# The recurrence's U copied and negated on ScalarE, ahead of the exponentials, in place of VectorE

## The chip, the cores and the metric

The program runs on one core of one Trainium2 chip. The metric is the time of one execution on the device, in microseconds (us); lower is better. A core has a matrix engine (TensorE, PE in the rows, with its weight loads as PEld), VectorE (DVE), ScalarE (ACT), GpSimd (POOL) and SyncE (SP), each with its own list of instructions in a fixed order. Engines wait for each other through semaphores.

## What is computed

Two layers of a backbone over 256 context and 256 latent tokens, model width 1024. Each layer has a mixer (a bidirectional RWKV-7 recurrence, windowed attention, gates), then a feed-forward part: dense in layer 0, 8 experts in layer 1. The change lies in the recurrence, 8 heads of 64, run over the tokens in both directions:

```python
def step(S, inp):
    r_t, w_t, k_t, v_t, kk_t, a_t = inp
    s_kk = jnp.einsum('dbhij,dbhj->dbhi', S, kk_t)
    S = S * w_t[..., None, :] - s_kk[..., None] * (kk_t * a_t)[..., None, :] + v_t[..., None] * k_t[..., None, :]
    return S, (jnp.einsum('dbhij,dbhj->dbhi', S, r_t) if emit else None)
```

## The kernel before

The order of each engine's work is written out by hand, one long function per engine; `need(signal, name)` is a wait for the instruction that was marked with that name, and each engine's completed instructions count up that engine's signal.

**Jobs.** The recurrence of a layer is cut into 8 jobs, one after the other: 4 pairs of heads (b) by two halves of the tokens (q = 0 is the context, q = 1 the latents). A job that has to give output tokens "emits": all 8 in layer 0, only those with q = 1 in layer 1. While a job runs, the engines also prepare the next one (`nxt` in the code) and finish the output of the one before (`prev`). Of the 16 jobs 14 have a next job in their layer.

**Inside a job.** 256 tokens are 4 chunks of 64. A first part computes the inverse matrices N of all chunks in 5 levels. The second part, here called the serial part, goes through the chunks c = 0 to 3 in order, for the two directions d = 0 and 1 side by side (d = 1 takes the chunks from the end). The state S of 128x64 goes from chunk to chunk. In each chunk:

- TensorE: R = products with S and V, into PSUM; ScalarE copies R to SBUF (`j_R`, line 1427).
- TensorE: U = N times R, into PSUM; VectorE copies U with factor -1 to SBUF (`j_Un`, line 1868).
- TensorE: the state product with `j_Un`, and, if the job emits, output products; VectorE multiplies the state by the chunk's decay and writes S (`j_S`, line 1873).

So R copy, U copy and S copy follow each other with one round of TensorE between any two. Each is a pair of instructions, one per direction.

**Work for the next job among the chunks.** On ScalarE, in chunk 0 after the copy of R: the 128x512 copy of `j_Bt`, then `decays(nxt)`, two exponentials of 128x512 that give P and Q of the next job. In chunk 2 after the copy of R: `load_table(ACT.Sqrt, 0)`, which is a table load and one activation of 128x1 that calls it up. On GpSimd: `by_decay(nxt)` (from line 2117 on), which needs P and then Q: a product with P (L2120), in a job whose successor emits a second one (L2122), then the first half of B (L2128), then the same again for the other direction. On TensorE: `gram_b(nxt, d, chunks)` multiplies B of direction d; its first piece stands at the end of chunk 1, that is ahead of the R products of chunk 2. Its wait is for `("B", nxt, d)` of GpSimd. On VectorE in chunk 2, after S: `first_mask(nxt, 0)` (L1773) and `both_masks(nxt, 0)` (L1780); then the copy of U of chunk 3, then `first_mask(nxt, 1)`, S of chunk 3 and `both_masks(nxt, 1)`.

All ScalarE copies and functions go through one helper, `af`, so they show as line 1174; all matmuls show as line 542.

Of the kernel before, what the change touches and what calls it, by code (L numbers as in the profile page):

```python
# [152 lines left out]
def build(nc, a, out, x_mid, vf_mid, book):  # L153
# [3 lines left out]
    ALU = mybir.AluOpType  # L157
    ACT = mybir.ActivationFunctionType
    AX = mybir.AxisListType
    ctx = ExitStack()  # L160
    with ctx:
# [47 lines left out]
        bank = [psum[:, 512 * i:512 * i + 512] for i in range(8)]  # L209
# [4 lines left out]
        pe_done = Signal(sem("pe_done"), "pe", book)  # L214
        act_done = Signal(sem("act_done"), "act", book)
        dve_done = Signal(sem("dve_done"), "dve", book)
# [218 lines left out]
        j_S, j_R, j_Un = (j3(n, 2) for n in ("S", "Rs", "Un"))  # L435
# [96 lines left out]
        def _(pe):  # L532
            seen = {}

            def need(sig, *key):
                n = sig.count(*key)
                if seen.get(sig.name, 0) < n:
                    seen[sig.name] = n
                    pe.wait_ge(sig.sem, n)
# [66 lines left out]
            for l in range(L):  # L606
# [199 lines left out]
                for jn, prev, nxt in layer_jobs(l):  # L806
# [114 lines left out]
                    for c in range(NCH):  # L921
                        chunk = [c, NCH - 1 - c]
                        for d in range(2):
                            if c:
                                need(dve_done, "state", *jn, c - 1, d)
                            pe_done.done(pair(bank[3 * d][:, 0:64], j_kr[:, 4 * d + chunk[d], 0, :], j_S[:, d, :], dst=1, start=False), "R", *jn, c, d)
                        for d in range(2):
                            st = bank[3 * d + 1][:, 0:64]
                            pair(st, id2, j_S[:, d, :], stop=False)
                            pair(st, j_Kt[:, 4 * d + chunk[d], :], j_Vt[:, chunk[d], :], start=False, stop=False)  # L930
                        if nxt is not None and c >= 2:
                            gram_b(nxt, c - 2, *((2,) if c == 2 else (1,)))
                        for d in range(2):
                            need(act_done, "R", *jn, c, d)
                            if c == 0:
                                need(dve_done, "n", *jn, 5, d)
                            pe_done.done(pair(bank[3 * d][:, 64:128], j_N[:, 4 * d + chunk[d], :], j_R[:, d, :], src=1), "U", *jn, c, d)
                        if emit:
                            for d in range(2):
                                s = 4 * d + chunk[d]  # L940
                                yb = bank[2][:, 64 * chunk[d]:64 * chunk[d] + 64]
                                pair(yb, j_S[:, d, :], j_kr[:, s, 1, :], start=(c == 0 and d == 0), stop=False, skip_group_check=True)
                                pair(yb, j_Vt[:, chunk[d], :], j_LQ[:, s, 1, :], start=False, stop=False, skip_group_check=True)
                        if c == 0:
                            need(act_done, "tok_b", *jn)
                        if nxt is not None and c >= 2:
                            gram_b(nxt, c - 2, *((3,) if c == 2 else (2,)))
                        for d in range(2):
                            need(dve_done, "U", *jn, c, d)
                            pe_done.done(pair(bank[3 * d + 1][:, 0:64], j_Bt[:, 4 * d + chunk[d], :], j_Un[:, d, :], start=False), "state", *jn, c, d)  # L950
                            if emit:
                                ins = pair(bank[2][:, 64 * chunk[d]:64 * chunk[d] + 64], j_Un[:, d, :], j_Q[:, 4 * d + chunk[d], :], start=False,
                                           stop=(c == NCH - 1 and d == 1), skip_group_check=True)
                                pe_done.done(ins, "y", *jn, c, d)
                            if c < NCH - 1:
                                from_values(c + 1, d)
                        if nxt is not None and c >= 1:
                            gram_b(nxt, c > 1, *((0, 1), (0,), (3,))[c - 1])
# [205 lines left out]
        def _(act):  # L1164
# [57 lines left out]
            for l in range(L):  # L1222
# [92 lines left out]
                def decays(jn):  # L1315
                    need(dve_done, "cum", *jn)
                    i4 = j_L.rearrange("p d (c t) -> p d c t", c=NCH)
                    af(jj_P[turn(jn)], i4, ACT.Exp, "P", *jn, scale=DECAY)
                    af(j_Q, j_L, ACT.Exp, "Q", *jn, scale=-DECAY)
# [65 lines left out]
                for jn, prev, nxt in layer_jobs(l):  # L1385
# [37 lines left out]
                    for c in range(NCH):  # L1423
                        for d in range(2):
                            need(pe_done, "R", *jn, c, d)
                            af(j_R[:, d, :], bank[3 * d][:, 0:64], ACT.Copy, "R", *jn, c, d)
                        if c == 0:
                            need(pe_done, "tok_b", *jn)
                            af(j_Bt, bank[6][:, :].rearrange("p (a b) -> p a b", b=64), ACT.Copy, "tok_b", *jn)
                            if nxt is not None:  # L1430
                                decays(nxt)
                        if c == 2 and nxt is not None:
                            load_table(ACT.Sqrt, 0)
                    if emits(jn):
# [151 lines left out]
        def _(dve):  # L1586
            seen = {}

            def need(sig, *key):
                n = sig.count(*key)  # L1590
                if seen.get(sig.name, 0) < n:
                    seen[sig.name] = n
                    dve.wait_ge(sig.sem, n)

            def dv(ins, *key, hold=True):

                dve_done.done(ins, *key)
                if hold:
                    dve.wait_ge(dve_done.sem, dve_done.n)
# [52 lines left out]
            for l in range(L):  # L1652
# [171 lines left out]
                for jn, prev, nxt in layer_jobs(l):  # L1824
# [38 lines left out]
                            if prev_emit:  # L1863
                                y_gate(prev, bank[7][:, 0:256])
                    for c in range(NCH):
                        for d in range(2):
                            need(pe_done, "U", *jn, c, d)
                            dv(ts(j_Un[:, d, :], bank[3 * d][:, 64:128], -1.0, None, ALU.mult), "U", *jn, c, d, hold=False)
                        if c == NCH - 1 and nxt is not None:
                            first_mask(nxt, 1)  # L1870
                        for d in range(2):
                            need(pe_done, "state", *jn, c, d)
                            dv(ts(j_S[:, d, :], bank[3 * d + 1][:, 0:64], chunk_decay(jn, d, c if d == 0 else NCH - 1 - c), None, ALU.mult),
                               "state", *jn, c, d, hold=c == NCH - 1)
                        if nxt is not None:
                            if c == 2:
                                first_mask(nxt, 0)
                                both_masks(nxt, 0)
                            elif c == 3:
                                both_masks(nxt, 1)  # L1880
# [400 lines left out]
```

## Time and profile before

| what | value |
|---|---|
| median of 3 runs | 2674.0 us (2670.83 to 2674.46) |
| the profiled execution: its time | 2663.91 us |
| its span, first to last instruction | 2662.0 us |
| mean granted TensorE clock | 0.971 of full speed |
| PE busy in the span | 93% |
| DVE / ACT / POOL busy in the span | 33% / 28% / 16% |
| the 8 jobs of layer 0 | within 280 to 508 us |
| the 8 jobs of layer 1 | within 1310 to 1550 us |

The profile comes from one execution, the times from others; the profiled one is 10.1 us below the median. Matmuls of 64x64 overlap, and the trace gives each a modelled end, so a PE that reads as busy in the recurrence can still be one that waits between short bursts.

### The profile page before, as it was taken

Reading aid. Unit: us, or ns where it says so; the run is one execution under the profiler, and the core shown is the slowest. Engines: PE = TensorE matmul, PEld = TensorE weight load, DVE = VectorE, ACT = ScalarE, POOL = GpSimd, SP = SyncE. Lnnn points to the kernel's source line nnn. Section 1 sums busy time; section 2 is a strip of 40 time slices with the busy share of each in tenths; the row PEclk is TensorE's granted clock in tenths of the full one; section 3 lists DMA queues with packets and bytes.
Section 4 is the critical chain, followed back from the end, with each engine's and each line's share of the span. In section 5 each row is a group of like instructions: output and inputs, shape, how many; then the busy total and the mean of one; then the engine's idle time right before and its main releaser. Section 6 shows DMA issues by size and latency. Waiting matters only on the chain.

```text
span 2662.0 us, 71081 instructions
## 1 busy us (share of the span) xinstructions
PE 2464.0 (93%) x33050; PEld 1659.0 (62%) x33050; DVE 869.0 (33%) x1829; ACT 737.4 (28%) x1460; POOL 414.6 (16%) x421
## 2 busy tenths in 40 slices
PE   5987999999899999978788898899999999999998
PEld 3765888766677777766587788444535354444535
DVE  5375666523522222157666545200000000000000
ACT  3335555412322223252565533100000000000000
POOL 2321555200000003452245500000000000000000
PEclk8997999999999999999899999799999999999999
DMA  7432000032244442331000033798999999999995
GB/s 328 158 136 79 5 4 4 30 123 95 82 169 179 158 170 87 111 146 48 17 5 4 5 131 116 287 370 353 376 364 390 362 391 360 373 364 366 377 363 209
DMA packets 41689, 512.08 MB, mean 192 GB/s; under 512 B 4784, under 2 KB 6192, under 8 KB 6448
## 3 DMA queue, kind: packets, MB, share of 16 engines
q1 hardware_dynamic: 39632, 492.96, 47.2%
q10 hardware_dynamic: 1296, 12.46, 1.2%
q8 instruction: 260, 4.26, 0.6%
q0 software_dynamic: 464, 2.10, 0.2%
q14 instruction: 37, 0.30, 0.0%
HBM read 503.31 MB, written 4.19 MB: 191 GB/s over the span
## 4 chain that ended last, share of the span: by engine, by line
PE 86%; DVE 8%; ACT 3%; issue 2%; DMA 1%; POOL 0%; DVEq 0%; SPq 0%; ACTq 0%
PE psum L542 84%; ACT work L1174 2%; DMA ring<-in_w_mod 1%; PE psum L1097 1%; DVE rstd L1699 1%; DVE hbuf L1636 1%; ACT L1174 1%; PE psum L683 1%; DVE work L1790 1%; DVE small L1717 0%; DVE proj L1692 0%; DVE work L1780 0%; DVE work L1746 0%; DVE work L1700 0%; DVE work L1845 0%
## 5 line engine op out<-in xcount | busy, mean ns | idle before, releaser
L542 PE MATMUL psum<-work 64*64 64x64 f32 (+5 forms) x12596 | 483.7, 240 | 73.2 <-ACT work L1174 16.9
L542 PEld LDWEIGHTS psum<-work 64*64 64x64 f32 (+4 forms) x12596 | 412.1, 139 | 131.9 <-issue 56.8
L542 PE MATMUL psum<-ring,work 128*32 128x512 f32 (+2 forms) x5568 | 453.2, 482 | 0.0
L542 PE MATMUL psum<-moe_ring,work 128*32 128x256 f32 (+2 forms) x5952 | 432.7, 448 | 0.0
L1174 ACT ACTIVATE work<-psum 128x256 f32<-128x256 f32 (+2 forms) x548 | 214.5, 412 | 705.3 <-PE psum L542 682.5
L542 PEld LDWEIGHTS psum<-ring,work 128*32 128x32 f32 x5568 | 178.4, 110 | 255.5 <-issue 208.9
L542 PEld LDWEIGHTS psum<-moe_ring,work 128*32 128x32 f32 x5952 | 191.8, 110 | 230.0 <-issue 162.7
L542 PE MATMUL psum<-in_h,in_w 128*128 128x512 f32 (+1 forms) x960 | 213.5, 381 | 21.6 <-DVE in_h L1650 10.8
L542 PE MATMUL psum<-gu_h_hi,gu_w 128*128 128x512 f32 x704 | 220.3, 394 | 12.4 <-ACT gu_h_hi L1174 10.5
L542 PEld LDWEIGHTS psum<-in_h,in_w 128*128 128x128 f32 x960 | 170.2, 195 | 60.7 <-issue 14.4
L2064 DVE TENSOR_TENSOR work<-psum,work 128x512 f32<-128x512 f32 (+1 forms) x48 | 27.0, 617 | 463.5 <-PE psum L542 463.5
L2053 DVE SCALAR_TENSOR_TENSOR work<-psum,modt,work 128x256 f32<-128x256 f32 x72 | 29.0, 476 | 435.5 <-PE psum L542 435.5
L542 PEld LDWEIGHTS psum<-gu_h_hi,gu_w 128*128 128x128 f32 x704 | 131.4, 189 | 51.1 <-ACT gu_h_hi L1174 11.3
L2161 POOL TENSOR_TENSOR ring_lo<-ring,dn_w 128x1024 fp32r<-128x1024 f32 (+1 forms) x24 | 56.2, 2343 | 576.3 <-ACT dn_w L1174 576.3
L542 PE MATMUL psum<-gu_h_lo,gu_w 128*128 128x512 f32 x352 | 137.5, 391 | 0.0
L542 PE MATMUL psum<-mo_h_hi,mo_w 128*128 128x512 f32 (+1 forms) x512 | 130.0, 345 | 0.0
L542 PE MATMUL psum<-work,co 64*64 64x64 f32 (+3 forms) x1294 | 109.7, 270 | 21.5 <-DVE work L1700 14.9
L2098 POOL TENSOR_TENSOR in_w<-ring,in_w 128x1024 fp32r<-128x1024 f32 x40 | 98.4, 2463 | 182.3 <-ACT in_w L1174 182.1
L1563 ACT ACTIVATE work<-psum 128x512 f32<-128x512 f32 (+1 forms) x48 | 22.6, 545 | 314.2 <-PE psum L1097 314.2
L2144 POOL TENSOR_TENSOR work<-work,co 128x256 f32<-128x256 f32 x160 | 101.6, 661 | 33.6 <-DVE work L1780 33.4
L1633 DVE TENSOR_TENSOR mo_w<-ring,mo_w 128x1024 fp32r<-128x1024 f32 x48 | 58.5, 1223 | 122.5 <-ACT mo_w L1174 122.4
L542 PEld LDWEIGHTS psum<-mo_h_hi,mo_w 128*128 128x128 f32 x512 | 88.5, 190 | 13.7 <-issue 3.6
(205 smaller groups left out, 2923.6 us busy)
## 6 DMA issues: line engine op xcount, KB each, us to landing
ring<-in_w_exp SPq DMA_DIRECT2D x56, 2048.0 KB, 11.4
moe_ring<-in_w_exp SPq DMA_DIRECT2D x56, 1536.0 KB, 8.2
moe_ring<-in_w_exp SPq DMA_DIRECT2D x40, 2048.0 KB, 11.1
ring<-in_w_exp SPq DMA_DIRECT2D x40, 1536.0 KB, 7.7
ring<-in_w_mod SPq DMA_DIRECT2D x24, 2048.0 KB, 8.2
ring<-in_w_mrg SPq DMA_DIRECT2D x16, 1536.0 KB, 6.7
ring<-in_w_gu SPq DMA_DIRECT2D x11, 2048.0 KB, 8.1
ring<-in_w_in SPq DMA_DIRECT2D x10, 2048.0 KB, 8.5
```

The costliest lines, as they stand in the source:

```text
L542: return pe.matmul(o_, lhsT, rhs, start=start, stop=stop, **kw)
L683: ins = pe.transpose(bank[2 + hh][:, 128 * kb:128 * kb + 128], probs(u)[:, hh, 128 * kb:128 * kb + 128], ident)
L1097: ins = pe.transpose(bank[3 + g][:, P * b:P * b + P], m_hid[:, g, P * b:P * b + P], ident)
L1174: act_done.done(act.activation(o_, i_, f, **kw), *key)
L1633: dv(tt(lo, raw_block(stage, l, i), hi.bitcast(f32), ALU.subtract), "wlo", stage, l, i, hold=False)
L1636: dv(tt(h3[:, k, :], x3[:, k, :], rstd[:, :], ALU.mult), "xr", stage, l, k)
L1699: dv(dve.reciprocal(rstd[:, at_], rstd[:, at_]))
L2053: ins = dve.scalar_tensor_tensor(x3[:, n, CTX:T], bank[3 + s][:, 256 * b:256 * b + 256], modv[:, 40 + n, 0:1], x3[:, n, CTX:T], ALU.mult, ...
L2064: ins = dve.tensor_tensor(m_hid[:, g, 0:EW[part]], bank[3 + g][:, 0:EW[part]], m_sil[:, g, 0:EW[part]], ALU.mult)
L2098: pool_done.done(pool.tensor_tensor(lo, raw_block("in", l, i), hi.bitcast(f32), ALU.subtract), "wlo", "in", l, i)
L2144: pool_done.done(pool.tensor_tensor(j_Um[:, lv, 4 * d:4 * d + 4, :], j_U[:, 4 * d:4 * d + 4, :], level[:, 2 * lv + d, :].unsqueeze(1).to_b ...
L2161: pool_done.done(pool.tensor_tensor(lo, raw, hi.bitcast(f32), ALU.subtract), "dnlo", n, p)
```

## The change

In chunk c ScalarE, instead of VectorE, copies U with the factor -1, right behind the copy of R (in chunk 0 behind the copy of `j_Bt`). The exponentials of the next job and the table load, which stood ahead of the place, now stand behind it. TensorE waits for ScalarE's signal where it waited for VectorE's.

```diff
@@ TensorE, in each chunk @@
                         for d in range(2):
-                            need(dve_done, "U", *jn, c, d)
+                            need(act_done, "U", *jn, c, d)
                             pe_done.done(pair(bank[3 * d + 1][:, 0:64], j_Bt[:, 4 * d + chunk[d], :], j_Un[:, d, :], start=False), "state", *jn, c, d)
@@ ScalarE, in each chunk, behind the copy of R @@
                         if c == 0:
                             need(pe_done, "tok_b", *jn)
                             af(j_Bt, bank[6][:, :].rearrange("p (a b) -> p a b", b=64), ACT.Copy, "tok_b", *jn)
-                            if nxt is not None:
-                                decays(nxt)
+                        for d in range(2):
+                            need(pe_done, "U", *jn, c, d)
+                            af(j_Un[:, d, :], bank[3 * d][:, 64:128], ACT.Copy, "U", *jn, c, d, scale=-1.0)
+                        if c == 0 and nxt is not None:
+                            decays(nxt)
                         if c == 2 and nxt is not None:
                             load_table(ACT.Sqrt, 0)
@@ VectorE, in each chunk @@
-                        for d in range(2):
-                            need(pe_done, "U", *jn, c, d)
-                            dv(ts(j_Un[:, d, :], bank[3 * d][:, 64:128], -1.0, None, ALU.mult), "U", *jn, c, d, hold=False)
                         if c == NCH - 1 and nxt is not None:
                             first_mask(nxt, 1)
```

ScalarE in the serial part of a job, before. The first row is the pair of R copies of chunk 0, then come the copy of `j_Bt` and the two exponentials, then the R copies of chunks 1 and 2 (four), the table load with its activation, and the R copies of chunk 3:

```order
L1174 ACTIVATE work<-psum 128x64 x2
L1174 ACTIVATE work<-psum 128x512
L1174 ACTIVATE work<-work 128x8x64
L1174 ACTIVATE work<-work 128x512
L1174 ACTIVATE work<-psum 128x64 x4
L1174 ACT_TABLE_LOAD
L1174 ACTIVATE small<-small 128x1
L1174 ACTIVATE work<-psum 128x64 x2
```

The same place with the change:

```order
L1174 ACTIVATE work<-psum 128x64 x2
L1174 ACTIVATE work<-psum 128x512
L1174 ACTIVATE work<-psum 128x64 x2
L1174 ACTIVATE work<-work 128x8x64
L1174 ACTIVATE work<-work 128x512
L1174 ACTIVATE work<-psum 128x64 x8
L1174 ACT_TABLE_LOAD
L1174 ACTIVATE small<-small 128x1
L1174 ACTIVATE work<-psum 128x64 x4
```

Two U copies stand ahead of the exponentials, the pair of U copies of chunk 2 stands ahead of the table load, and the pair of chunk 3 behind it.

VectorE in the serial part, before (L1868 is U, L1873 is S, L1773 and L1780 are the masks of the next job):

```order
L1868 TENSOR_SCALAR work<-psum 128x64 x2
L1873 TENSOR_SCALAR work<-psum,work 128x64 x2
L1773 TENSOR_TENSOR work<-psum,co 128x256
L1780 TENSOR_TENSOR work<-psum,co 128x4x2x64
L1868 TENSOR_SCALAR work<-psum 128x64 x2
L1773 TENSOR_TENSOR work<-psum,co 128x256
L1873 TENSOR_SCALAR work<-psum,work 128x64 x2
L1780 TENSOR_TENSOR work<-psum,co 128x4x2x64
```

The same place with the change (the masks are now lines 1776 and 1783):

```order
L1873 TENSOR_SCALAR work<-psum,work 128x64 x6
L1776 TENSOR_TENSOR work<-psum,co 128x256
L1783 TENSOR_TENSOR work<-psum,co 128x4x2x64
L1776 TENSOR_TENSOR work<-psum,co 128x256
L1873 TENSOR_SCALAR work<-psum,work 128x64 x2
L1783 TENSOR_TENSOR work<-psum,co 128x4x2x64
```

The U copy of chunk 3 stood behind the two masks and is gone from this list. TensorE's and GpSimd's own instructions and their order stay as they were.

## Rows read from the trace of the kernel before

**Rows 1.** The page, busy time of each engine over the span

```profile
PE 2464.0 (93%) x33050; PEld 1659.0 (62%) x33050; DVE 869.0 (33%) x1829; ACT 737.4 (28%) x1460; POOL 414.6 (16%) x421
```

**Rows 2.** The page, chain that ended last, by engine

```profile
PE 86%; DVE 8%; ACT 3%; issue 2%; DMA 1%; POOL 0%; DVEq 0%; SPq 0%; ACTq 0%
```

**Rows 3.** Busy time by stretch: jobs of layer 0, of layer 1

```profile
280.00:508.00 228.00, 207.73 (x7290) 186.80 (x7287) 142.88 (x411) 124.68 (x297) 117.53 (x161) 1.00 0.02 4
1310.00:1550.00 240.00, 209.78 (x7367) 186.30 (x7367) 145.40 (x428) 130.21 (x307) 119.58 (x161) 0.97 0.02 4
```

**Rows 4.** Groups by form: the copies of S, U (DVE), R (ACT)

```profile
L1873 DVE TENSOR_SCALAR work<-psum,work 128x64 f32<-128x64 f32 x128 | 33.5, 282 | 19.2 <-PE psum L542 18.7
...
L1868 DVE TENSOR_SCALAR work<-psum 128x64 f32<-128x64 f32 x128 | 24.7, 221 | 48.0 <-PE psum L542 46.6
```

```profile
L1174 ACT ACTIVATE work<-psum 128x64 f32<-128x64 f32 x128 | 25.6, 222 | 60.3 <-PE psum L542 60.0
```

**Rows 5.** Timeline of ACT, a job of layer 1 (start us, us)

```profile
1396.66 0.83 ACT L1174 ACTIVATE work<-psum 128x64 f32<-128x64 f32 x3 [0.68 <-PE psum L542]
1397.37 1.15 ACT L1174 ACTIVATE work<-work 128x512 f32<-128x512 f32 x2
1398.86 0.41 ACT L1174 ACTIVATE work<-psum 128x64 f32<-128x64 f32 x2 [0.34 <-PE psum L542]
1401.00 0.34 ACT L1174 ACTIVATE work<-psum 128x64 f32<-128x64 f32 x2 [1.73 <-PE psum L542]
1401.36 1.28 ACT L1174 ACT_TABLE_LOAD   x1
1402.65 0.20 ACT L1174 ACTIVATE small<-small 128x1 f32<-128x1 f32 x1
1403.08 0.41 ACT L1174 ACTIVATE work<-psum 128x64 f32<-128x64 f32 x2 [0.23 <-PE psum L542]
```

**Rows 6.** Timeline of DVE, the same job

```profile
1397.40 0.35 DVE L1868 TENSOR_SCALAR work<-psum 128x64 f32<-128x64 f32 x2 [0.39 <-PE psum L542]
1398.14 0.48 DVE L1873 TENSOR_SCALAR work<-psum,work 128x64 f32<-128x64 f32 x2 [0.39 <-PE psum L542]
1399.52 0.42 DVE L1868 TENSOR_SCALAR work<-psum 128x64 f32<-128x64 f32 x2 [0.90 <-PE psum L542]
1400.18 0.48 DVE L1873 TENSOR_SCALAR work<-psum,work 128x64 f32<-128x64 f32 x2 [0.24 <-PE psum L542]
1401.71 0.36 DVE L1868 TENSOR_SCALAR work<-psum 128x64 f32<-128x64 f32 x2 [1.05 <-PE psum L542]
...
1403.09 0.68 DVE L1780 TENSOR_TENSOR work<-psum,co 128x512 f32<-128x512 f32 x1
1403.89 0.36 DVE L1868 TENSOR_SCALAR work<-psum 128x64 f32<-128x64 f32 x2
```

**Rows 7.** Timeline of POOL, the same job

```profile
1398.08 0.68 POOL L2120 TENSOR_TENSOR work<-work 128x256 f32<-128x256 f32 x1 [2.81 <-ACT work L1174]
1398.72 0.69 POOL L2122 TENSOR_TENSOR work<-proj,work 128x256 f32<-128x256 f32 x1
1399.49 0.72 POOL L2128 TENSOR_TENSOR work<-work 128x256 f32<-128x256 f32 x1
```

**Rows 8.** Timeline of PEld, window 1400.24 to 1400.32: first load of `gram_b`

```profile
1400.27 0.14 PEld L542 LDWEIGHTS psum<-work 64*64 64x64 f32 x2
```

**Rows 9.** Timeline of ACT, a job of layer 0

```profile
382.44 0.35 ACT L1174 ACTIVATE work<-psum 128x64 f32<-128x64 f32 x2 [1.74 <-PE psum L542]
...
385.03 0.46 ACT L1174 ACTIVATE work<-psum 128x64 f32<-128x64 f32 x2 [0.72 <-PE psum L542]
```

**Rows 10.** Timeline of DVE, the same job of layer 0

```profile
383.19 0.36 DVE L1868 TENSOR_SCALAR work<-psum 128x64 f32<-128x64 f32 x2 [1.05 <-PE psum L542]
...
385.88 0.35 DVE L1868 TENSOR_SCALAR work<-psum 128x64 f32<-128x64 f32 x2
```

## The prediction, written before the changed kernel was run

> **What bounds the kernel now.** I read the page first: TensorE is busy for 93% of the span and VectorE for 33% [rows 1], and the chain that ended last is 86% TensorE, 8% VectorE, 3% ScalarE [rows 2]. That view says that relieving VectorE by itself is worth nothing. But the change lies in two stretches, the jobs of layer 0 and of layer 1, 228 and 240 us [rows 3], and there the averages mislead: TensorE reads as busy, while the row times show a chain. So the next view is the timeline of ScalarE and VectorE in one job. In chunk 1 the copies follow each other with nothing in between but one round of TensorE: R at 1398.86, U at 1399.52, S at 1400.18 [rows 5, 6]. In every pair the copy starts on an engine that had been idle and was released by a matmul. The serial part of a job is thus a chain R, U, S, and a delay of any of its copies delays the job, unless TensorE had something else to do at that moment. There are 4 chunks in 16 jobs, 64 links of each kind, and the groups have 128 instructions each [rows 4].
>
> **The copy itself costs nothing either way.** Removed are 128 copies on VectorE of 221 ns, added 128 of the same form on ScalarE; the row for the form there is the copy of R, 222 ns [rows 4]. That leaves the handing over. R to U is ScalarE, TensorE, VectorE and takes 0.66 us (1398.86 to 1399.52). U to S is VectorE, TensorE, VectorE and takes 0.66 (1399.52 to 1400.18). S to R is VectorE, TensorE, ScalarE and takes 0.72 (1398.14 to 1398.86), of which the longer copy, 282 instead of 221 ns, is 0.06: again 0.66 [rows 4 to 6]. Neither engine is released, or releases, faster than the other. I take 0 for the 64 links. The reading is good to 0.02 us, which gives a bound of about 1.3 us on either side.
>
> **What stands ahead of U on ScalarE: chunk 0.** The copy of `j_Bt` ends its turn when the exponentials start, at 1397.37 [rows 5] (the three copies of that row are the two of R and this one). U was ready for VectorE at 1397.40 [rows 6]. So ScalarE is free just in time, and U costs 0 there; the cover is 0.03 us thin.
>
> **What now stands behind U: the exponentials.** Two copies of 64 columns start 0.12 us apart (0.34 for the pair less 0.22 for one, rows 4, 5). The exponentials start at 1397.40 + 0.24 = 1397.64 instead of 1397.37, 0.27 later. They take 1.15, so they end at 1398.79, and R of chunk 1 comes at 1398.86 [rows 5]: not delayed, with 0.07 us to spare.
>
> GpSimd is. It starts when P is there, at 1398.08, and runs two products of 0.68 and 0.69, then the first B, which starts at 1399.49 and takes 0.72, so it ends at 1400.21 [rows 7]; TensorE's first weight load of `gram_b` is at 1400.27 [rows 8], 0.06 behind. TensorE was waiting for it. As `gram_b` stands ahead of the R products of chunk 2, the 0.27 goes on to R, U and S in full here. This holds in the 4 jobs of layer 1 that do not emit and have an emitting successor: 4 x 0.27 = 1.1 us. The 3 jobs of layer 1 whose successor does not emit leave out the 0.69 product, so B comes 0.69 earlier and nothing is delayed. In the 7 of layer 0 TensorE has output products to issue first and reaches `gram_b` later. Bounds: 0 and 0.27 each; I take 0.12, as TensorE arrives 0.1 to 0.2 us later there by my reading, and some of these jobs also have idle time of TensorE behind it that takes a delay up: 7 x 0.12 = 0.85. Together **+1.95**.
>
> **The table load.** In chunk 2 it started 0.36 behind the R pair (1401.00 to 1401.36), its activation 1.29 later, and all was done at 1402.85, before R of chunk 3 at 1403.08: hidden [rows 5]. With the change it starts 0.36 behind the U pair. The next copy, R of chunk 3, can start 0.36 + 1.29 + 0.12 = 1.77 us after U of chunk 2 at the earliest. Before, it started 1403.08 - 1401.71 = 1.37 after it [rows 5, 6]: a delay of 0.40. That is the short end. The long end is a job of layer 0 where it started 385.03 - 383.19 = 1.84 after it [rows 9, 10]: delay 0. I read the same distance in all 14 jobs that load a table: the 4 non-emitting ones of layer 1 have the 0.40, the other 10 lie between, 0.22 on average. Sum 4 x 0.40 + 10 x 0.22 = 3.8.
>
> Part of it comes back. U of chunk 3 stood behind a mask on VectorE: the mask ran from 1403.09 to 1403.77, U followed at 1403.89 with no idle time, while R was at 1403.08 and would have had U ready 0.66 to 0.71 later, at 1403.75 to 1403.79 [rows 6]; in layer 0 385.88 against 385.03 + 0.71 = 385.74 [rows 9, 10]. On ScalarE nothing stands ahead. That is 0.14 us in the 9 jobs that show it, 1.3 us. And the second direction's R was later than the first anyway (the pair took 0.41 instead of 0.34, rows 5), so its delay is smaller by 0.07 at least; over the jobs I take another 0.5. Together 3.8 - 1.3 - 0.5 = **+2.0**.
>
> The Trainium skill, page "ScalarE: Activation LUTs", section "What ACT_TABLE_LOAD costs", puts a switch of tables at about 2.66 us, 1.28 for the load and 1.38 for a drain. The trace agrees with the 1.28 and not with the drain: the activation starts 1.29 behind the load, and R 1.72 behind it. By the page's figure R of chunk 3 could not start before 0.36 + 2.66 = 3.0 us behind U, and an estimate of the sum would be some 17 us higher.
>
> **Sum.** 0 + 1.95 + 2.0 = +4.0 us on the profiled execution's 2663.9, that is 2667.9. The median of the runs is 10.1 us higher, and a difference is carried over to it: 2674.0 + 4.0 = **2678.0 us**, 0.15% slower. A measurement of this kernel tells about 0.2%, here 5.3 us, from no change, so this counts as no change.
>
> **The rivals.**
>
> 1. *ScalarE's queue costs in full, slower.* Mechanism: R of chunk 3 stands behind the table load, and R of chunk 2 behind `gram_b`, which stands behind GpSimd, which stands behind the later exponentials. Price if neither TensorE's own work nor the freed VectorE gives anything back: 14 x 0.40 = 5.6, 11 x 0.27 = 3.0, together +8.6: 2682.6 us. It decides from the point where R of chunk 3 starts directly behind the load's activation in all 14 jobs. For it: the thin margins of 0.03, 0.06 and 0.07 us. Against it: the 1.84 of [rows 9, 10].
> 2. *TensorE is the bound there and hides all of it.* TensorE reads as busy for 207.73 of 228 us [rows 3]. Then copies may come 0.1 to 0.4 us later for nothing: 2674.5 us. Against it: the idle times before each copy in [rows 5, 6], all ended by a matmul that had just been released. That the copy of U is not on the chain at all would give the same.
> 3. *Faster.* If two copies of the chain next to each other on one engine save a tenth of a microsecond in the handing over, 64 x 0.1 = 6.4 us: 2667.6. Against it: the three equal distances of 0.66.
> 4. *The table load holds ScalarE for as long again as it takes.* Its 1.28 us once more ahead of R of chunk 3, in 14 jobs, is 17.9 us on top of the forecast: 2678.0 + 17.9 = about 2696. Against it: R of chunk 3 only 1.72 us behind the start of the load [rows 5]. This is the drain of the page named above.
>
> **How the numbers follow.** Forecast 0.50, rival 1 0.30, rival 2 0.12, rival 3 0.05, rival 4 0.03. The first and the third of these are within 0.2%: 0.62. Rivals 1 and 4 are slower: 0.33; rival 3 is faster: 0.05. Range: at the low end the bound of the links (-1.3), only the sure 1.1 at `gram_b` and 0.8 of the table, +0.6, less the 3.2 us by which one of the runs lay under the median: 2671. At the high end rival 1 and the bound of the links, +9.9, or 2684. Rivals 3 and 4 are left out.
>
> **What the changed profile would show.** Right: 128 more ScalarE copies of 128x64, mean 222 ns; in the job at rows 5 to 8 the pair of exponentials 0.24 behind U; POOL's B and the load of `gram_b` about 0.27 later against U of chunk 0; R of chunk 3 at 1.77 behind U of chunk 2 with no idle time ahead of it, where it was 1.37; U of chunk 3 at 0.66 to 0.71 behind R, where it was 0.81 to 0.85; the two stretches together some 4 us longer, all else equal. Wrong: ScalarE's U starting later against R than 0.66 in chunk 1 (a slower hand-over), R of chunk 1 behind the exponentials (the 0.07 gone), the stretches as long as before (rival 2), or a time change outside them.

## The result, and the profile after

| | before | after |
|---|---|---|
| median, both on one chip | 2674.0 us (7 runs, 2669.55 to 2676.44) | 2683.29 us (7 runs, 2677.46 to 2687.85) |
| ratio, 95% interval | | 1.0038 [1.0026, 1.0049] |
| the profiled execution, its span | 2663.91, 2662.0 us | 2683.46, 2681.6 us |
| mean granted TensorE clock | 0.971 | 0.971 |

The change costs 9.3 us. The forecast was +4.0, "within 0.2%". It is slower by more than that, and the time lies inside the range of 2671 to 2684. The page of the kernel after answers [rows 1, 2]: 128 instructions went from DVE to ACT, and PE has as many as before.

```profile
span 2681.6 us, 71095 instructions
...
PE 2471.8 (92%) x33050; PEld 1665.0 (62%) x33050; DVE 844.1 (31%) x1701; ACT 756.7 (28%) x1588; POOL 414.3 (15%) x421
...
PE 86%; DVE 7%; ACT 3%; issue 2%; DMA 1%; POOL 1%; DVEq 0%; SPq 0%; ACTq 0%; POOLq 0%
```

These rows hide the cause, with one exception. The page of before counts 71081 instructions, this one 71095. The 14 more are semaphore waits of TensorE (418 instead of 404), which the busy times do not count. So the sentence ahead of the prediction that TensorE's own instructions stay as they were is wrong by these 14.

**Where the time lies.** From the first to the last S copy (DVE L1873) of a layer, the two profiled executions take 217.6 and 205.3 us before, 224.6 and 218.0 after. That is 19.7 us more, while outside these two stretches they agree within 0.6 us. This one pair is further apart than the medians (19.6 against 9.3 us), so sizes are taken below from several executions. TensorE's clock is not the difference: it was granted 1.00 of full speed in both stretches before, 1.00 and 0.99 after.

**The job of [rows 5 to 8], after.** ScalarE first. The first row joins the copy of `j_Bt` and the two new U copies, then come the exponentials, then R and U of chunk 1, R and U of chunk 2, the table load, R and U of chunk 3.

```profile
1407.74 0.82 ACT L1174 ACTIVATE work<-psum 128x512 f32<-128x512 f32 x3
1408.43 1.17 ACT L1174 ACTIVATE work<-work 128x512 f32<-128x512 f32 x2
1409.76 0.41 ACT L1174 ACTIVATE work<-psum 128x64 f32<-128x64 f32 x2 [0.16 <-PE psum L542]
1410.41 0.41 ACT L1174 ACTIVATE work<-psum 128x64 f32<-128x64 f32 x2 [0.24 <-PE psum L542]
1412.07 0.34 ACT L1174 ACTIVATE work<-psum 128x64 f32<-128x64 f32 x2 [1.24 <-PE psum L542]
1412.76 0.34 ACT L1174 ACTIVATE work<-psum 128x64 f32<-128x64 f32 x2 [0.35 <-PE psum L542]
1413.11 1.28 ACT L1174 ACT_TABLE_LOAD   x1
1414.40 0.20 ACT L1174 ACTIVATE small<-small 128x1 f32<-128x1 f32 x1
1414.51 0.32 ACT L1174 ACTIVATE work<-psum 128x64 f32<-128x64 f32 x2
1415.15 0.34 ACT L1174 ACTIVATE work<-psum 128x64 f32<-128x64 f32 x2 [0.32 <-PE psum L542]
```

VectorE in the same job (S of chunks 0, 1, 2, then the masks, and S of chunk 3), then S of chunk 3 in the kernel before, and GpSimd up to the first B in the kernel after:

```profile
1409.04 0.47 DVE L1873 TENSOR_SCALAR work<-psum,work 128x64 f32<-128x64 f32 x2 [1.42 <-PE psum L542]
1411.07 0.48 DVE L1873 TENSOR_SCALAR work<-psum,work 128x64 f32<-128x64 f32 x2 [1.55 <-PE psum L542]
1413.41 0.48 DVE L1873 TENSOR_SCALAR work<-psum,work 128x64 f32<-128x64 f32 x2 [1.87 <-PE psum L542]
...
1416.49 0.59 DVE L1873 TENSOR_SCALAR work<-psum,work 128x64 f32<-128x64 f32 x2
```

```profile
1405.25 0.59 DVE L1873 TENSOR_SCALAR work<-psum,work 128x64 f32<-128x64 f32 x2
```

```profile
1409.16 0.68 POOL L2120 TENSOR_TENSOR work<-work 128x256 f32<-128x256 f32 x1 [3.90 <-ACT work L1174]
1409.79 0.68 POOL L2122 TENSOR_TENSOR work<-proj,work 128x256 f32<-128x256 f32 x1
1410.56 0.72 POOL L2128 TENSOR_TENSOR work<-work 128x256 f32<-128x256 f32 x1
```

Counted from S of chunk 0 (1398.14 before, 1409.04 after):

| | before | after | later |
|---|---|---|---|
| exponentials | -0.77 | -0.61 | 0.16 |
| R of chunk 1 | 0.72 | 0.72 | 0 |
| POOL's first B | 1.35 | 1.52 | 0.17 |
| R of chunk 2 | 2.86 | 3.03 | 0.17 |
| R of chunk 3 | 4.94 | 5.47 | 0.53 |
| S of chunk 3 | 7.10 | 7.45 | 0.35 |

The delays come in the order that the prediction described: R of chunk 1 is not delayed, B carries its lateness to R of chunk 2, and R of chunk 3 starts right behind the table load's activation with no idle time in its row. It stands 1.75 behind U of chunk 2 (1414.51 - 1412.76), forecast 1.77. It comes 1.40 behind the start of the load. By the Trainium skill, page "ScalarE: Activation LUTs", section "What ACT_TABLE_LOAD costs", it would be 2.66; that drain is not in this trace, before or after.

**What the prediction did not look at: TensorE's own idle time.** The view of waits, engine PE, one row each: first the kernel before, then after. Columns: what was waited for, us in total, times, longest.

```profile
PE psum L542 <- issue: 20.6, 38, 1.4
```

```profile
PE psum L542 <- issue: 31.9, 50, 1.8
```

"issue" is idle time that no semaphore explains; there is 11.3 us more of it after the change. One of its places is the fourth job of layer 0, just behind `first_m`. TensorE's timeline before, and then after, at the same instructions:

```profile
390.72 0.43 PE L542 MATMUL psum<-work,co 64*64 64x256 f32 x2
390.74 0.37 PE L542 MATMUL psum<-work 64*64 64x64 f32 x6
390.99 0.60 PE L542 MATMUL psum<-work,co 64*64 64x256 f32 x4
```

```profile
392.64 0.43 PE L542 MATMUL psum<-work,co 64*64 64x256 f32 x2
392.66 0.37 PE L542 MATMUL psum<-work 64*64 64x64 f32 x6
392.91 0.38 PE L542 MATMUL psum<-work,co 64*64 64x256 f32 x1
394.25 0.59 PE L542 MATMUL psum<-work,co 64*64 64x256 f32 x3 [0.96 <-issue]
```

The same matmuls, and after the change a hole: one matmul starts at 392.91, the next at 394.25. In both executions VectorE's next row is the one that needed them, at 391.49 with 0.58 idle ahead of it, and at 394.73 with 1.90:

```profile
391.49 0.42 DVE L1786 TENSOR_TENSOR work<-psum,proj 128x256 f32<-128x256 f32 x1 [0.58 <-PE psum L542]
```

```profile
394.73 0.42 DVE L1789 TENSOR_TENSOR work<-psum,proj 128x256 f32<-128x256 f32 x1 [1.90 <-PE psum L542]
```

The page has a queue `q8 instruction` with 260 transfers of 16 KB (4.26 MB in all). TensorE has 66526 records in the trace, 259.9 times 256, so I read this queue as the one that brings TensorE's instructions, 256 to a transfer. The DMA view of the kernel before over 387.80 to 390.00 us, in 40 slices of 0.055 us, shows one such transfer; so does that of the kernel after over 389.70 to 391.90 us:

```profile
DMA  0000090000000000000000000000000000000000
...
q8 instruction: 1, 0.02, 3.6%
```

```profile
DMA  0000000000000000000000000000000000000009
...
q8 instruction: 1, 0.02, 2.7%
```

The last pair of S copies of this job, before and then after:

```profile
387.56 0.59 DVE L1873 TENSOR_SCALAR work<-psum,work 128x64 f32<-128x64 f32 x2
```

```profile
389.48 0.60 DVE L1873 TENSOR_SCALAR work<-psum,work 128x64 f32<-128x64 f32 x2
```

The second copy of the pair, the last one, starts at 387.87 before and 389.79 after. So the transfer starts 0.23 us behind it before, at 388.10, and 2.07 behind it after, at 391.86. TensorE goes on 2.4 us behind that start, at 394.25.

### The profile page after: what moved, and what is told of

Same layout as the page of the kernel before. It is cut to its first block, busy times and chain, and to the rows that moved or that the text cites. A ratio compares the mean times of both kernels' runs of the same rounds, so it can differ in the third digit from the quotient of the medians.

```text
span 2681.6 us, 71095 instructions
## 1 busy us (share of the span) xinstructions
PE 2471.8 (92%) x33050; PEld 1665.0 (62%) x33050; DVE 844.1 (31%) x1701; ACT 756.7 (28%) x1588; POOL 414.3 (15%) x421
## 3 DMA queue, kind: packets, MB, share of 16 engines
q8 instruction: 260, 4.26, 0.7%
## 4 chain that ended last, share of the span: by engine, by line
PE 86%; DVE 7%; ACT 3%; issue 2%; DMA 1%; POOL 1%; DVEq 0%; SPq 0%; ACTq 0%; POOLq 0%
PE psum L542 84%; ACT work L1174 2%; PE psum L1097 1%; DVE rstd L1702 1%; DMA ring<-in_w_mod 1%; DVE hbuf L1639 1%; PE psum L683 1%; ACT L1174 1%; DVE small L1720 0%; DVE proj L1695 0%; DVE work L1793 0%; DVE work L1749 0%; DVE rstd L1664 0%; DVE work L1703 0%; DVE hbuf L1648 0%
## 5 line engine op out<-in xcount | busy, mean ns | idle before, releaser
L1174 ACT ACTIVATE work<-psum 128x64 f32<-128x64 f32 (+2 forms) x676 | 234.9, 376 | 703.5 <-PE psum L542 680.6
L542 PEld LDWEIGHTS psum<-gu_h_hi,gu_w 128*128 128x128 f32 x704 | 131.6, 189 | 50.5 <-ACT gu_h_hi L1174 11.3
```

Of the source, the lines that this page charges most:

```text
L542: return pe.matmul(o_, lhsT, rhs, start=start, stop=stop, **kw)
L1174: act_done.done(act.activation(o_, i_, f, **kw), *key)
```

## The experiments

All ran five rounds against the kernel before. The theory at the start was the prediction's own terms, ScalarE's queue. The rivals were something on TensorE, and a difference in the chip or the execution.

### 1. Is it there again, and is it the waits?

Both kernels once more, then two that touch only TensorE's waits at `first_m`. There the change's diff shows nothing, and yet the 14 extra instructions come from it. `first_m(nxt)` waits for VectorE's "uq" (the products of the next job's first masks) and then for "um0", which VectorE finishes later. The wait for "uq" used to be left out, as TensorE had waited for VectorE's U of chunk 3, which stands behind "uq" on VectorE. With U on ScalarE that cover is gone, and the helper `need` issues the wait.

The kernel before, again, and the change, again:

> The kernel before, unchanged, once more. Its profile tells how much of a trace repeats. In the first profile the serial parts of the 16 jobs (from the first S copy to the last) took 127.8 us together, and TensorE's gaps over 0.2 us that no semaphore explains were 22.3 us in layer 0 and 18.6 us in layer 1. If the supply theory (A: TensorE's own instruction stream stalls at places that follow from the program) is right, the same places stall again, 41 +- 3 us in all. If it is chance (C), the sum differs by 5 us or more. Time ratio 1.000 +- 0.001.

> The changed kernel, once more. A: its unexplained gaps are again 54 +- 3 us against 41 of before, and the parts outside the serial ones are again some 16 us longer than before. B (the queue on ScalarE costs the time, in the serial parts): the serial parts are 131.0 us again, and the parts outside them come down to those of before. C: the sum of gaps lies anywhere between the two. Time ratio 1.0038 as measured.

The change without the wait (the wait for "um0" covers it):

```diff
@@ a_one_wait, on the kernel after, first_m @@
-                    need(dve_done, "uq", *jn, 0)
+                    if dve_done.count("um0", *jn, 1) < dve_done.count("uq", *jn, 0):
+                        need(dve_done, "uq", *jn, 0)
```

> The changed kernel with one wait less in each of the 14 jobs that have a successor: first_m waits for um0 alone, which VectorE signals later than uq of direction 0. TensorE then issues as many instructions as before the change (404 wait instructions of its own instead of 418), in the same places. A: the gaps go back to about 41 us and the ratio falls to 1.0015 (the +4 us of the serial parts stays). B: no change, 1.0038.

The kernel before with the wait:

```diff
@@ b_extra_wait, on the kernel before, first_m @@
+                    if jn != layer_jobs(jn[0])[0][0]:
+                        pe.wait_ge(dve_done.sem, dve_done.count("uq", *jn, 0))
```

> The kernel before with one more wait of TensorE in the 14 jobs, for a value that VectorE has passed, at the place where the changed kernel has its 14 more. U stays on VectorE. A: TensorE's stream is shifted as in the changed kernel, gaps rise from 41 to about 54 us, ratio 1.002 to 1.004. B: ratio 1.000.

| kernel | ratio | interval |
|---|---|---|
| b_again | 1.0006 | 0.9997 to 1.0014 |
| a_again | 1.0031 | 1.0019 to 1.0043 |
| a_one_wait | 0.9997 | 0.9987 to 1.0008 |
| b_extra_wait | 1.0019 | 1.0009 to 1.0029 |

The effect is there again, 8 us. Without the wait it is gone, and the wait alone, with U where it always was, costs 5 us. ScalarE's queue is not the larger part. (a_one_wait has 402 wait instructions, not the 404 of its expectation: the first job of each layer loses its wait too.)

### 2. How much is ScalarE's queue?

`a_one_wait` also drops the wait in the first job of each layer. `a_same` keeps that one, so that TensorE's stream is the one of the kernel before, instruction for instruction. `a_same_2` is the same kernel again. The `s_` kernels are `a_same` with U on ScalarE in some chunks only: 1 and 3; 1, 2 and 3; 0, 1 and 3.

```diff
@@ a_same, on the kernel after, first_m @@
-                    need(dve_done, "uq", *jn, 0)
+                    if jn == layer_jobs(jn[0])[0][0]:
+                        need(dve_done, "uq", *jn, 0)
@@ s_13, besides: TensorE, ScalarE, VectorE @@
-                            need(act_done, "U", *jn, c, d)
+                            need(act_done if c in (1, 3) else dve_done, "U", *jn, c, d)
...
-                        for d in range(2):
+                        for d in range(2 if c in (1, 3) else 0):
                             need(pe_done, "U", *jn, c, d)
                             af(j_Un[:, d, :], bank[3 * d][:, 64:128], ACT.Copy, "U", *jn, c, d, scale=-1.0)
...
+                        for d in range(0 if c in (1, 3) else 2):
+                            need(pe_done, "U", *jn, c, d)
+                            dv(ts(j_Un[:, d, :], bank[3 * d][:, 64:128], -1.0, None, ALU.mult), "U", *jn, c, d, hold=False)
```

> The changed kernel with TensorE's instruction stream position for position that of the kernel before: first_m of a next job waits for um0 alone, the first job of a layer keeps both waits (404 wait instructions, as before). Only the engine that copies U differs. The traces so far have all of TensorE's unexplained gaps at one place of its stream, instruction 193 of every 256. A (position): these gaps sum to those of before, 41 to 49 us, and what is left is the queue on ScalarE: +0.35 us in each of 4 jobs, +0.2 in 7, about 3 us, ratio 1.001. B (queue alone): ratio 1.003 to 1.004.

> The changed kernel at the positions of the kernel before, once more, for the size of what ScalarE's queue costs: 1.0007 [0.9998, 1.0017] in the first run. From the S copies: +0.35 us in 4 jobs, +0.17 in 7 and nothing in the others, 2.6 us or 1.0010.

> U on ScalarE in chunks 1 and 3 only, on VectorE in chunks 0 and 2, with TensorE's stream as before. The exponentials and the table load stand where they stood. Own theory of the serial part: nothing is delayed, chunk 3 gains 0.14 us in 9 jobs and chunk 1 0.04 in 14, about -2 us: ratio 0.999. If ScalarE's copies cost time by themselves, it is at or above 1.000.

> TensorE's stream as before. U on ScalarE in chunks 1, 2 and 3, on VectorE in chunk 0: the exponentials stand where they stood, the table load stands behind U of chunk 2. Own theory of the serial part: S of chunk 3 (direction 0) against S of chunk 0 comes at 7.10 + 0.20 = 7.3 us in the 4 non-emitting jobs of layer 1 (7.10 before, 7.45 in the changed kernel), S of chunk 2 at 4.2 as before. About +1 us in all: ratio 1.000 to 1.001.

> TensorE's stream as before. U on ScalarE in chunks 0, 1 and 3, on VectorE in chunk 2: the exponentials stand behind U, the table load where it stood. Own theory: S of chunk 2 at 4.37 as in the changed kernel (4.22 before), S of chunk 3 at 7.10 + 0.15 - 0.1 = 7.15 in the same jobs. About +1 us: ratio 1.000 to 1.001.

| kernel | U on ScalarE in | ratio | interval | the job of rows 5: R of chunk 3, S of chunk 3 |
|---|---|---|---|---|
| before | none | | | 4.94, 7.10 |
| s_13 | 1, 3 | 0.9996 | 0.9986 to 1.0005 | 4.93, 7.07 |
| s_123 | 1, 2, 3 (table load) | 0.9999 | 0.9988 to 1.0011 | 5.32, 7.29 |
| s_013 | 0, 1, 3 (exponentials) | 1.0009 | 1.0000 to 1.0018 | 5.14, 7.28 |
| a_same | all | 1.0007 | 0.9998 to 1.0017 | 5.52, 7.49 |
| a_same_2 | all | 1.0010 | 0.9999 to 1.0020 | 5.52, 7.49 |

The last column is counted from S of chunk 0. The ratios can't be told from each other or from 1, but the job's own times can. The table load alone makes R of chunk 3 later by 0.38 and S by 0.19. The exponentials alone make S later by 0.18. Together they are 0.35 to 0.39. In s_13 nothing but R stands ahead of U of chunk 3 on ScalarE, and yet U starts 0.81 behind R, as with VectorE's mask ahead of it (5.74 against 5.75 from S of chunk 0). R and U of chunk 3 on ScalarE in s_13:

```profile
1405.69 0.42 ACT L1175 ACTIVATE work<-psum 128x64 f32<-128x64 f32 x2 [0.21 <-PE psum L542]
1406.50 0.34 ACT L1175 ACTIVATE work<-psum 128x64 f32<-128x64 f32 x2 [0.39 <-PE psum L542]
```

ScalarE sat idle for 0.39 us ahead of U, until a matmul released it. U comes 0.64 behind R only in the kernels where R itself is late. So that distance was not the mask's; something on TensorE held it, and it takes up part of R's delay. The earlier U of chunk 3 that the expectation of s_13 counted on isn't there.

### 3. Does it matter where the stream's 16 KB transfers fall?

In the trace's records of single instructions, TensorE's unexplained gaps of over 0.21 us in the recurrence all lie at one place of each 256 instructions, the 193rd or 194th. "Gaps" is from here on the time from the instruction before to the one at these two places, added up over both layers; the ordinary distance, a few hundredths of a microsecond, is in it. It is 37 and 42 us in the two executions of the kernel before, 52 and 43 in those of the change, 46 in b_extra_wait and 38 in a_one_wait. The 54 that a_again and b_extra_wait were expected to show did not come: a large part of the first profile's excess was that one execution's own, and the sum of the gaps alone does not tell the two kernels apart.

Waits that are added or dropped move the stream against these places. So a few matmuls were put at the head of TensorE's program (4 instructions each, not the 2 that the first expectations below assume; their result is not used). The trace counts one wait less in each of these kernels, so the stream moves by one instruction less than the table says.

```diff
@@ b_shift64 (range 32), b_shift128 (64), b_plus8 (2), b_plus16 (4), on the kernel before @@
                     need(act_done, "csil")
+                    for _ in range(32):
+                        mm(bank[0][0:32, 0:2], csil[:, 0:32], csil[:, 0:2])
                     mod_rows(0, 0)
@@ a_half: range(32) on the kernel after; s13_quarter: range(16) on s_13 @@
```

> The kernel before with 32 matmuls of 32x2, that is 64 instructions, put in at TensorE's start, while it waits for the first weights. They write a PSUM place that is overwritten later, and take no time that counts. Every later instruction stands 64 further in the stream, so the places at 193 of 256 fall on others. A: the gaps move to those and their sum changes by some us, the time by 0.1 to 0.4% either way, most of all in the parts outside the serial ones. B and C: ratio 1.000.

> The same with 64 matmuls, 128 instructions. A: again a different sum, either way, and the gaps again at 193 of 256. B and C: ratio 1.000.

> The changed kernel with the 32 matmuls at TensorE's start. In the trace they are 128 instructions (each is two weight loads and two matmuls), half of a block of 256, and the 64 matmuls of the run before were a whole block, which gave 0.9992, while half a block gave 1.0024. Position theory: the places at 193 of 256 fall on other instructions again, and the time leaves 1.003 by 0.1% or more, to either side; the gaps stay at 193. If position is worth nothing once the 14 waits are in, it is 1.003 to 1.004.

> U on ScalarE in chunks 1 and 3 only, and 16 matmuls, 64 instructions, at TensorE's start. The two together, to see whether another position is better than that of the kernel before: position theory gives anything from 0.997 to 1.003 with the gaps again at 193 of 256; a ratio of 0.998 or less would be a version that beats both kernels.

> The kernel before with 2 matmuls (8 instructions) at TensorE's start, while it waits for weights. The 14 waits of the changed kernel shift the stream by 7 on average over layer 0 and up to 14 in layer 1. If so small a shift is enough to matter (position), this leaves 1.000 by 0.1% or more; if the waits themselves cost (0.3 to 0.5 us each where they stand), it is 1.000 +- 0.001.

> The same with 4 matmuls, 16 instructions. Position: again off 1.000, by another amount, either way. Waits themselves: 1.000 +- 0.001.

| kernel | stream moved by | ratio | interval | gaps, us |
|---|---|---|---|---|
| b_plus8 | 8 | 1.0006 | 0.9996 to 1.0017 | 37.6 |
| b_plus16 | 16 | 1.0004 | 0.9993 to 1.0015 | 41.4 |
| s13_quarter | 64 | 1.0019 | 1.0011 to 1.0028 | 49.5 |
| b_shift64 | 128 | 1.0024 | 1.0015 to 1.0034 | 50.5 |
| b_shift128 | 256 | 0.9992 | 0.9982 to 1.0002 | 44.8 |
| a_half (on after) | 128 | 1.0043 | 1.0029 to 1.0057 | 45.2 |

Half a block costs 0.24%, a whole one nothing. b_shift128 adds more instructions than any other of these and is not slower than before, so it is the place and not the added work. The column of gaps, from one execution each, does not order these kernels by time: a_half and b_shift128 have the same sum and lie 0.5% apart. The change adds 1 to 14 instructions by the end, and shifts of 8 and 16 cost nothing that can be measured. A shift by itself does not explain the change.

One comparison here bears on the next section. With the stream moved by half a block the change still costs 0.19% (a_half against b_shift64, 1.0043 against 1.0024, about 5 us, with intervals that overlap).

### 4. Is it the wait's place?

`b_far_wait` puts the wait into level 2 of the next job, where it is long satisfied, instead of at `first_m`. `b_early_wait` and `a_early_wait` put it into chunk 3 ahead of the waits for U. All three have 418 waits in the trace, 14 more than before, as the change has.

```diff
@@ b_far_wait, on the kernel before, level 2 @@
                         if lv == 2:
+                            if nxt is not None:
+                                pe.wait_ge(dve_done.sem, dve_done.count("uq", *jn, 0))
+                                pe.wait_ge(dve_done.sem, dve_done.count("uq", *jn, 1))
@@ a_early_wait, on the kernel after (b_early_wait: the same with pe.wait_ge, on the kernel before) @@
+                        if nxt is not None and c == 3:
+                            need(dve_done, "uq", *nxt, 0)
                         for d in range(2):
                             need(act_done, "U", *jn, c, d)
```

> The kernel before with one more wait instruction of TensorE in each of the 14 jobs, in level 2 of the inverse, in place of first_m; the values were passed long ago. The stream is longer by the same 14, at another place of each job. Position: 1.001 to 1.003, as with the waits at first_m (1.0019). Waits themselves, at first_m: 1.000.

> The change with TensorE's wait for the products of the next job's first masks (uq) moved from first_m to chunk 3, ahead of the waits for U: as many wait instructions in TensorE's stream as in the change. Theory (the wait at first_m makes the next 16 KB instruction transfer start later in 4 of the 14 jobs, 4.5 us of stall in all): the transfers start as in the kernel before there, the four stalls of 0.8 to 1.9 us are gone, and only the queue's own cost stays: 1.001, as the change without the wait (1.0007 and 1.0010). Rival (any 14 extra waits beside ScalarE's U cost as much, by the stream's shift or otherwise): 1.003 to 1.004, as the change.

> The kernel before with a wait for the next job's uq in chunk 3, ahead of the waits for U, where VectorE's order makes it satisfied whenever U is: 14 wait instructions more. Theory (the place decides): 1.000 within 0.1%, with no stall above 0.5 us of the kind seen with the wait at first_m in jobs 2, 3, 6 and 9. Rival (an extra wait near the end of the serial part costs wherever it stands): 1.002, as the same wait at first_m (1.0019).

The ratios: b_far_wait 1.0003 [0.9994, 1.0012], a_early_wait 1.0015 [1.0004, 1.0027], b_early_wait 1.0015 [1.0006, 1.0024]. The last missed what was expected of it (1.000 within 0.1%). By time alone it can't be told from b_extra_wait (1.0019) either, so the times show that the place counts for b_far_wait, and for the change (1.0038 and 1.0031 against 1.0015), but not for b_early_wait.

The traces say more. Four of the 14 jobs with a next one show a difference that repeats in every execution. For each: the start of the 16 KB transfer, counted from the job's last S copy, and the gap of TensorE at the next of its 256-instruction places.

| kernel | layer 0, 3rd job | layer 0, 4th | layer 0, 7th | layer 1, 2nd | gaps |
|---|---|---|---|---|---|
| before | -0.99, 0.01 | 0.23, 0.21 | -0.20, 0.04 | -0.13, 0.02 | 0.3 us |
| a_same | -0.99, 0.01 | 0.56, 0.21 | -0.40, 0.04 | -0.21, 0.02 | 0.3 us |
| b_far_wait | -0.48, 0.00 | -0.24, 0.15 | -0.30, 0.01 | -0.31, 0.03 | 0.2 us |
| b_early_wait | -0.91, 0.01 | 0.50, 0.37 | -0.31, 0.01 | -0.29, 0.02 | 0.4 us |
| a_early_wait | -0.89, 0.01 | -0.24, 0.16 | -0.31, 0.01 | -0.31, 0.01 | 0.2 us |
| b_extra_wait | 0.78, 0.77 | 2.07, 1.88 | 1.01, 1.16 | 0.90, 1.06 | 4.9 us |
| after | 0.77, 1.05 | 2.07, 1.50 | 1.01, 0.88 | 0.94, 1.33 | 4.8 us |
| a_again | 0.77, 1.05 | 2.06, 1.64 | 0.98, 1.15 | 0.90, 1.06 | 4.9 us |

In the three kernels of this table with the wait at `first_m`, and in no other, the transfer starts 1.0 to 2.3 us later in these four jobs, to within 0.04 us the same in each kernel, and TensorE stands still for 4.8 us in all, 4.5 more than before. The other kernels whose stream is not moved at the head and that lack this wait (b_again, a_one_wait, a_same_2 and the three s_) have no late transfer in these jobs either: none starts later than 0.49 us behind the last S copy in the fourth job, or than 0.36 in the other three. b_far_wait and the two early ones have as many waits, and in the fourth job of layer 0 their stream and that of b_extra_wait stand at the same instruction when the transfer is due; theirs starts in time. The transfer in the DMA view, in 40 slices: b_extra_wait over 387.2 to 390.2 us (the last S copy at 387.31), then b_far_wait over 391.4 to 393.6 (the last S copy at 391.77):

```profile
DMA  0000000000000000000000000000090000000000
```

```profile
DMA  0090000000000000000000000000000000000000
```

TensorE's timeline in b_extra_wait at the instructions shown above:

```profile
390.43 0.38 PE L542 MATMUL psum<-work,co 64*64 64x256 f32 x1
392.16 0.59 PE L542 MATMUL psum<-work,co 64*64 64x256 f32 x3 [1.35 <-issue]
```

and in b_far_wait:

```profile
394.64 0.37 PE L542 MATMUL psum<-work 64*64 64x64 f32 x6
394.89 0.60 PE L542 MATMUL psum<-work,co 64*64 64x256 f32 x4
```

The row of "issue" in the view of waits goes the same way: first b_extra_wait, then a_early_wait.

```profile
PE psum L542 <- issue: 27.4, 49, 1.4
```

```profile
PE psum L542 <- issue: 23.6, 42, 1.8
```

So it is shown that the wait at `first_m` costs about 5 us (b_extra_wait, 0.0019 of 2668.9 is 5.1), and that with it four transfers come late and TensorE stands still just there for 4.8 us. That the one is the whole of the other is argued from the two sizes. Four things stay open. Why a wait there holds up the transfer, and one in chunk 3 or level 2 doesn't, no run shows. Why b_early_wait costs 4 us without such gaps (its gaps in all are 43.3 us, against 37 and 42 of the kernel before) isn't known either; in its trace half of the 13 us by which it is longer than the first profile lies outside the two stretches. In a_half the four stalls are not there (behind the transfers of those four jobs TensorE's gaps add up to 1.4 us, in b_shift64 to 2.3), and the change still costs its 0.19%, so the four transfers explain the change only where the stream stands as it does here. And between a_same and a_early_wait, 1.0007 to 1.0015, the intervals overlap.

## Why the prediction was wrong

**The step that failed** stands in front of the sum. TensorE's instructions were taken to "stay as they were", and nothing was costed there. I followed who waits for U, and not which other waits the wait for U had made needless. The removed dependence of TensorE on VectorE covered a second one; 14 waits appeared, and they cost about 5 us in b_extra_wait, with 4.8 us of gaps at four late transfers in the traces. None of the four rivals has this mechanism. Rival 1 gave 2682.6 us, close to the 2683.3 measured, but for another reason.

**The copy itself, 0.** Right as far as it shows: s_13 has 64 of the 128 copies on ScalarE and takes 0.9996, and in chunk 1 the distances from R to U and from U to S are 0.65 and 0.66 (1409.76, 1410.41, 1411.07) as before. In chunk 0 they are not quite: from R to S it is 1.53 instead of 1.48 in this job (1396.66 to 1398.14 before), 0.05 us, as in most of the 16 jobs.

**Exponentials, +1.95.** The path was right, through POOL and `gram_b` to R of chunk 2, with R of chunk 1 in time. The size was over: 0.17 us in the job of the rows instead of 0.27, as U came earlier against the exponentials than the sum had it.

**Table load, +2.0.** R of chunk 3 stands 1.76 behind U of chunk 2 in 12 of the 14 jobs (forecast 1.77). On average over the 14 it is 1.780 in five executions with U on ScalarE, against 1.543 in two without: 0.237 x 14 = 3.3 us, forecast 3.8. U of chunk 3 follows R by 0.670 on average instead of 0.824, which gives back 0.154 x 14 = 2.2; I had 1.3 and 0.5. The term nets +1.1. Its reason for the return, VectorE's mask, was wrong, as s_13 shows.

**The sum of my own terms** is measured by the three executions of the change without the wait's effect: a_one_wait 0.9997, a_same 1.0007, a_same_2 1.0010, mean 1.0005, +1.3 us with an uncertainty of about as much. The traces' serial parts (first to last S copy, 16 jobs) come to 129.1 us in the mean of all seven executions with U of every chunk on ScalarE, and to 128.0 in the mean of all nine with none, +1.1 (the nine lie between 126.8 and 129.5), and the 0.05, if it is in all 16 jobs, lies ahead of them: +1.9. So +1.3 to +1.9, both uncertain by more than 1 us, stands where the forecast had +4.0, and it is "no change" by itself.

**The account of the +9.3** (interval +7.0 to +13.1; a_again +8.3): the queue 1.3 to 1.9, the four late transfers 4.5 to 4.8, together 6 to 7. The other 2 to 3 us or so are within what the runs leave uncertain, or belong to what b_early_wait showed and I could not place. In the one profiled pair, 19.7 us apart, the gaps at the 256-instruction places account for 15.1 (52.4 against 37.3) and the serial parts for 3.2 (some of the gaps lie in the serial parts). Gaps vary by several us between executions of one kernel (37.3 and 41.7 for before).

**The checks that the prediction named.** R of chunk 3 at 1.77 with no idle time: yes. B 0.27 later: 0.17, and R of chunk 2, behind `gram_b`, the same 0.17. Time outside the stretches: none. U of chunk 3 at 0.66 to 0.71: 0.64. The stretches some 4 us longer: no, and this is the one that pointed to a missing term.

No version beats the kernel before: the best, b_shift128, s_13 and a_one_wait (0.9992, 0.9996, 0.9997), can't be told from it.

## What to carry to other kernels

When work moves from one engine to another, list the waits on the old engine that were left out because another wait already covered them; where a helper drops needless waits by itself, count each engine's instructions in both programs, those that read as not busy among them. In this kernel a wait that was already satisfied still cost time at one place of TensorE's stream (1.0019) and none that could be measured at another (1.0003). And where TensorE issues many small matmuls, moving everything behind a point by half a block of 256 instructions can cost as much as such a change (0.24% here), so a difference of 0.2% is read with the stream's length beside it.

## What the runs showed of the hardware that I had not expected

- TensorE's instructions come in transfers of 16 KB, 256 instructions each, and at one place of each 256 it went on no earlier than 2.15 us after the start of such a transfer. In the 16 jobs the time at these places adds up to 35 to 52 us in an execution.
- The same program moved by 128 instructions took 1.0024 [1.0015, 1.0034], and by 256 instructions 0.9992 [0.9982, 1.0002].
- With one wait more at one place, which in b_extra_wait was satisfied before TensorE came to it, the next transfer started 1.0 to 2.3 us later in four of 14 jobs, at the same distance from the last S copy in three kernels.
